# Norm of the gated heads: sums by 32 columns of ones over 512 tokens, inverse roots spread by one-row products

## What was changed

The sums are made the other way round: the ones are stationary, 32 columns of them, and a head's squares of 512 tokens are the moving operand. Head hd's sums come out on partitions 32 hd to 32 hd + 31 (the same row 32 times) with tokens in the free dimension, so the four heads fill bank 4. Square root and reciprocal go over that whole 128 x 512 picture, in the tile `code`. The spread takes one row of each head (partition 32 hd) as the moving operand and a row of 128 ones as the stationary one.

```diff
-    grms, ginv = hb[:, 0:GLA_HEADS * SB], hb[:, GLA_HEADS * SB:2 * GLA_HEADS * SB]
+    ginv = code
...
             def sums():
                 pe.wait_ge(gsq_done, 2 * l + 2)
                 for hd in range(GLA_HEADS):
-                    for b in range(SB):
-                        n = SB * hd + b
-                        last = pe.matmul(ps[:, 4, n:n + 1], gsq[:, hd, b * P:(b + 1) * P], ones[:, 0:1],
-                                         start=True, stop=True)
+                    last = pe.matmul(ps[32 * hd:32 * hd + 32, 4, :], ones[:, 0:32], gsq[:, hd, :],
+                                     start=True, stop=True)
                 last.then_inc(gss_psum, 1)
 
             def spread():
                 pe.wait_ge(gr_done, l + 1)
                 pe.wait_ge(gy_raw, 2 * l + 2)
                 for hd in range(GLA_HEADS):
-                    for b in range(SB):
-                        n = SB * hd + b
-                        last = pe.matmul(ps[:, SPREAD[hd], b * P:(b + 1) * P],
-                                         ginv[:, n:n + 1].to_broadcast([P, P]), ident[:], start=True, stop=True)
+                    row = slice(32 * hd, 32 * hd + 1)
+                    last = pe.matmul(ps[:, SPREAD[hd], :], ones[row, :], ginv[row, :], start=True, stop=True)
                     if hd % 2:
                         last.then_inc(gr_mm, 1)
...
             def root():
                 act.wait_ge(gss_psum, l + 1)
-                act.activation(grms, ps[:, 4, 0:GLA_HEADS * SB], ACT.Sqrt, bias=eps_c[:],
-                               scale=1.0 / GLA_DV).then_inc(grt_done, 1)
+                act.activation(ginv[:], ps[:, 4, :], ACT.Sqrt, bias=eps_c[:], scale=1.0 / GLA_DV).then_inc(grt_done, 1)
...
             def inverse():
                 dve.wait_ge(grt_done, l + 1)
-                dve.reciprocal(ginv, grms).then_inc(gr_done, 1)
+                dve.reciprocal(ginv[:], ginv[:]).then_inc(gr_done, 1)
```

## What the kernel has to compute

```python
def rmsnorm(x, g):
    xf = x.astype(jnp.float32)
    y = xf * lax.rsqrt(jnp.mean(xf * xf, axis=-1, keepdims=True) + EPS)
    return (y * g.astype(jnp.float32)).astype(x.dtype)

def hybrid_layer(x, ...):
    x = x + 0.5 * swiglu(rmsnorm(x, ffn1_norm), ffn1_wg, ffn1_wu, ffn1_wd)
    h = rmsnorm(x, mix_norm)
    proj = h @ w_in
    na_q, na_k, na_v, g_q, g_k, g_v, g_r, gf_code, gb_code = jnp.split(proj, offsets, axis=-1)
    na_o = neighbourhood_attention(...)
    na_o = rmsnorm(merge_heads(na_o), na_gain)
    ...
    gla_o = rmsnorm(o_fwd + o_bwd, gla_gain).astype(x.dtype)      # per head, 128 values
    gla_o = merge_heads(gla_o) * jax.nn.silu(g_r)
    x = x + jnp.concatenate([na_o, gla_o], axis=-1) @ w_out
    x = x + 0.5 * swiglu(rmsnorm(x, ffn2_norm), ffn2_wg, ffn2_wu, ffn2_wd)
    return x
```

## The kernel as it stood

| | |
|---|---|
| median of 3 runs | 3283.05 us (3282.6 to 3284.55) |
| the profiled execution, its own time | 3285.07 us |
| its span, first to last instruction | 3283.3 us |
| mean granted TensorE clock | 0.995 of 2.4 GHz |
| TensorE busy | 3229.6 us, 98% |
| VectorE, ScalarE, GpSimd busy | 54%, 35%, 13% |

### Its profile

How to read it: one execution, slowest core, us unless ns; L and a number is a source line. 1 busy time by engine, 2 the same in 40 slices (tenths; PEclk the granted TensorE clock), 3 DMA queues, 4 the chain that set the end, 5 groups by cost and what they waited for, 6 DMA issues and landing times. The chain is left out here.

```text
span 3283.3 us, 40524 instructions
## 1 busy us (share of the span) xinstructions
PE 3229.6 (98%) x15310; PEld 2645.4 (81%) x15310; DVE 1785.4 (54%) x1928; ACT 1139.1 (35%) x1315; POOL 418.0 (13%) x319
## 2 busy tenths in 40 slices
PE   7999999999899999999999999999999999999998
PEld 6887888877788888888877888888888877888887
DVE  7775534459653445544575654345444575664344
ACT  4453312249432223322342433223322342533221
POOL 1001000110100025000252120003000143130002
PEclk9999999999999999999999999999999999999999
DMA  3112222322122224222211122324222221122322
GB/s 150 65 59 71 103 102 90 111 100 71 65 90 102 90 103 122 95 96 98 94 65 52 52 103 80 111 85 134 92 101 97 82 77 54 63 90 83 109 85 82
DMA packets 46196, 293.19 MB, mean 89 GB/s; under 512 B 5424, under 2 KB 5936, under 8 KB 17936
## 3 DMA queue, kind: packets, MB, share of 16 engines
q1 hardware_dynamic: 44640, 287.04, 24.9%
q0 software_dynamic: 1456, 4.79, 0.9%
HBM read 289.70 MB, written 2.10 MB: 89 GB/s over the span
## 5 line engine op out<-in xcount | busy, mean ns | idle before, releaser
L1853 DVE TENSOR_TENSOR w_lo<-w_raw,w_hi 128x2048 fp32r<-128x2048 f32 (+1 forms) x285 | 664.8, 2333 | 242.7 <-ACT w_hi L1425 242.4
L885 PE MATMUL ps<-xg_hi,w_hi 128*128 128x512 f32 x1920 | 749.7, 390 | 2.2 <-DVE w_lo L1853 2.2
L885 PE MATMUL ps<-xg_hi,w_lo 128*128 128x512 f32 x1920 | 747.1, 389 | 0.0
L885 PE MATMUL ps<-xg_lo,w_hi 128*128 128x512 f32 x1920 | 747.0, 389 | 0.0
L1425 ACT ACTIVATE w_hi<-w_raw 128x2048 fp32r<-128x2048 f32 (+1 forms) x287 | 542.7, 1891 | 535.1 <-PE ps L885 357.5
L885 PE MATMUL ps<-hid_hi,w_hi 128*128 128x512 f32 x1216 | 473.3, 389 | 0.1
L885 PE MATMUL ps<-hid_hi,w_lo 128*128 128x512 f32 x1216 | 473.1, 389 | 0.0
L885 PE MATMUL ps<-hid_lo,w_hi 128*128 128x512 f32 x1216 | 473.1, 389 | 0.0
L885 PEld LDWEIGHTS ps<-xg_hi,w_hi 128*128 128x128 f32 x1920 | 360.4, 188 | 79.2 <-issue 4.9
L885 PEld LDWEIGHTS ps<-xg_lo,w_hi 128*128 128x128 f32 x1920 | 360.4, 188 | 76.3 <-issue 1.4
L885 PEld LDWEIGHTS ps<-xg_hi,w_lo 128*128 128x128 f32 x1920 | 360.4, 188 | 74.9
(11 more groups left out here) (357 smaller groups left out, 4025.5 us busy)
## 6 DMA issues: line engine op xcount, KB each, us to landing
w_raw<-up_dram SPq DMA_DIRECT2D x120, 1024.0 KB, 4.8
w_raw<-in_dram SPq DMA_DIRECT2D x42, 1024.0 KB, 4.8
w_raw<-down_dram SPq DMA_DIRECT2D x32, 1024.0 KB, 4.8
w_raw<-down_dram SPq DMA_DIRECT2D x32, 768.0 KB, 4.3
w_raw<-down_dram SPq DMA_DIRECT2D x32, 640.0 KB, 3.8
w_raw<-out_dram SPq DMA_DIRECT2D x14, 1024.0 KB, 4.8
w_raw<-out_dram SPq DMA_DIRECT2D x8, 768.0 KB, 4.4
w_raw<-memk_dram SPq DMA_DIRECT2D x4, 1024.0 KB, 5.3
```

The source lines that it names most:

```text
L885: last = pe.matmul(to, (w_hi, w_lo)[wp][:, q, t:t + P], parts[xp], start=(k == 0 and m == 0), stop=(k == p.ktiles - 1 and m == 2))
L1853: dve.tensor_tensor(w_lo[:, q, 0:w], w_raw[:, q, 0:w], w_hi[:, q, 0:w].bitcast(F32), ALU.subtract)\
```

## Timing with the edit

New time over old: 0.9956, so close to no change.

The changed kernel takes 3268.46 us (median of 5 runs, 3267.26 to 3273.36), the kernel before 3282.6 (5 runs, 3279.38 to 3284.55). The ratio is 0.9956, with a 95% interval from 0.9946 to 0.9967; the medians differ by 14.1 us or 0.43%. Forecast were 3267.6 us and 0.47%, in a range from 3265.5 to 3278.5. The profiled execution of the changed kernel took 3271.29 us, span 3269.5.

A forecast was written before the change was run, and what follows sets the result against it. TensorE, busy 98% of the span, was taken as the bound. Stage gains of 7.89 and 7.92 us made 15.8, less 0.4 for VectorE's wait 15.4: 3283.05 - 15.4 = 3267.6 us, range 3265.5 to 3278.5.

The forecast's parts named there:

- TensorE sets the end: Whole kernel: a microsecond off TensorE's own work is one off the end, unless another engine is then late.
- Sums, 1.16 us a stage: Four sum matmuls in four column groups run side by side: 1.16 us, gain 2.63 and 2.94 us in the two stages.
- The doubtful term: The sums' 1.16 us: whether column groups overlap, which no trace row showed; 3.74 us if in a row, chance 0.25.
- Spread, 1.16 us: Four spread matmuls on four row groups run side by side: 1.16 us in place of 3.49, gain 2.33 us a stage.
- The clock holds: Over scores and block 12, the clock no longer falls without one-column records: gains 0.93 plus 2.00 or 1.72 us a stage.
- argument from the spread: The old spread, 128-column matmuls, kept clock 1.00; taken as a sign that wide records do not lower it.
- Scores and block 12: TensorE's work after the sums: scores 1.07 us in place of 2.00, block 12 5.56 us in place of 7.56 and 7.28.
- Root and reciprocal: Between sums and spread, now 128 x 512: root 0.69 us in place of 0.27, reciprocal 3.35 in place of 0.25.
- VectorE's cover 0.2 us, a charge of 0.2 us a stage: VectorE's lead before TensorE turns the values shrinks from 3.6 us to about 0.2; 0.2 us a stage charged.
- Size: Total gain of both stages: 15.8 us less 0.4 us charge is 15.4 us, 0.47% less time.
- The sum on TensorE: Gains of sums, scores, block 12 and spread: 7.89 us in the first stage, 7.92 in the second, together 15.8.
- The slower rival: One-row products lower the clock over spread and block 13, 2.9 us a stage, no overlap: 5.9 us slower, chance 0.04.

The follow-up runs named there:

- e6: The changed kernel with one more 128 x 384 reciprocal on VectorE, output unused, in both gated stages; 3273.18 us, ratio 0.9967.
- e9: The changed kernel with sums in two column groups and spread in two row groups, in turn, in place of four; 3278.83 us (one run).

## Review

### Where the prediction was right, and where not

- *TensorE sets the end.* Yes. The stages gave 15.8 us net, the runs 14.1 with an interval of about 11 to 18 us (0.33% to 0.54% of 3283).
- *Sums, 1.16 us a stage.* 1.00, plus about 0.1 before it, in both. The doubtful term came out on the taken side: column groups overlap as row groups do, though all write one bank. In a row the bound was 3.74 and is 3.55.
- *Spread, 1.16 us.* 1.07. Two groups 1.92 (bound 2.02), one group 3.73 (3.74).
- *The clock holds.* Yes: it was 1.00 over the new spread in four groups and block 13 in six stages of six, and from the new sums to block 12 in six of six. Its reason, one column per weight load, is at best a part of it: 32 columns still lost it in two stages of four, and eight one-column matmuls did not lower it in either stage. Stretch and form both count. And its argument from the spread, that 128 columns or more a record keep 1.00, misses a case: the one-row spread of 512 columns in one group lowers it.
- *Scores and block 12.* 1.06 against 1.07; block 12 5.69 against 5.56. 0.1 us of it is the gap ahead of the spread's first matmul, which the forecast had in the spread's term: with the old spread behind it block 12 takes 5.59.
- *Root and reciprocal.* 0.69 and 3.35 us, as taken.
- *VectorE's cover 0.2 us, a charge of 0.2 us a stage.* Cover 0.56 us, no wait. The second scaling ended 13.84 us after the first sum and not 14.3: the sums were 0.16 us shorter, and VectorE's records overlap by 0.08 us behind the reciprocal and by 0.09 at the eviction of block 12, where I had put 0 and 0.05 between them. That term, the charge of 0.4 us in all, should have been nothing.
- *Size.* The sum on TensorE was 15.8 us and the stages gave 15.8. That it fits so closely is in part luck: the two sums gave 0.3 us more than forecast and the two spreads 0.2 more, block 12 0.3 less, and the gaps ahead of the sums took 0.2. Less the charge the forecast was 15.4; between the medians 14.1, within what runs of one kernel differ by.
- *The slower rival.* Its mechanism exists, but only with the spread in one row group (four stages of four), or two (one of two). With four it has not shown.

The page "TensorE: Matmul & The Clock Gate" of the Trainium skill, section "Part 3: Packing small matmuls — row/col tiling", has four row groups at 3.07 times and three column groups at 2.38 times. Here four row groups gave 3.73 / 1.07 = 3.5 times in f32, more than the page's figure; the measurement decides. Four column groups gave 3.55 / 1.00 = 3.5 times; three were not run.

### What to carry to other kernels

A reduction or a broadcast made by many narrow matmuls on a busy TensorE is worth turning so that the long side moves and each piece has its own group of 32 columns or rows: eight records then take little more than the time of two. Look at the granted clock over the work behind such a stretch too; here a third of the gain lay in blocks that the edit does not touch. And price what the turned layout costs the other engines against their queue up to the next wait: the reciprocal grew thirteen times and stayed hidden by half a microsecond.

### What the runs showed of the hardware

- Matmuls on other row groups start ahead of their turn. The gate codes are issued as group 0, 0, 1, 1 and their loads still come in pairs. Issued strictly in turn, the records of group 1 could not start before the fourth of group 0, 3 x 0.43 = 1.29 us in, and the eight would need 3.0 us (an estimate from the 0.43 us of a record); they took 1.93.
- Column groups of one PSUM bank are written side by side: 1.00 us for four, 1.84 for two, 3.55 for one.
- One fall of the clock cost from 1.5 us (block 13 behind a spread in a row) to 3.1 us (the kernel before), and the same kernel with 32 moving columns shows it in one stage or the other from execution to execution. A single profile can't price it.
- Another 7.5 us between executions come from the first 55 us of the program, which are alike in all kernels: VectorE's instruction there starts from 2.7 us earlier (e6) to 4.8 us later (e9) than in the kernel before, and the latest three are those with the early fall of the clock. How the 6 us between runs of one kernel divide between this and the falls in the stages stays open.
